# Key norms of half of the cached tiles beside the last tile but one

### Which function is being tuned?

```python
def expand_latent(c, w_kv_up, kn_nope_g):
    b, l = c.shape[:2]
    kv = (c @ w_kv_up).reshape(b, l, MLA_HEADS, QK_NOPE + V_DIM)
    return rmsnorm(kv[..., :QK_NOPE], kn_nope_g), kv[..., QK_NOPE:]

# sample frames: cache rows and new rows together
c_all = jnp.concatenate([cache_kv_latent, c_s], axis=1)
kr_all = jnp.concatenate([cache_k_rope, kr_s], axis=1)
kn_s, v_s = expand_latent(c_all, w_kv_up, kn_nope_g)
attn_s = attend_block(qn_s, qr_s, pos_s // CHUNK, kn_s, kr_all, v_s, k_chunk_s)
```

### What was edited?

For cached tiles 0 to 7, key product, square, sum and power now run beside tile 7, at places 3, 4, 6, 7, 9, 10, 11 and 12, all through one PSUM bank that the setup of the sample queries also uses. For cached tiles 8 to 15 they run beside tile 8, at every even place. The scores stay where they were. Two setup copies on ScalarE come earlier in its list. The eight powers beside tile 7 stand on GpSimd after `bonus` and before `receptance`.

```diff
--- before.py
+++ after.py
@@ -220,6 +220,8 @@
     sqs = [sqa, sqb]
     diag, pcs = (x.rearrange("p (f n) -> p f n", f=2) for x in (diag, pcs))
     sc = area[:, 0:CT * HQ].rearrange("p (t n) -> p t n", n=HQ)
+    AHEAD = (3, 4, 6, 7, 9, 10, 11, 12)
+    NA = len(AHEAD)
     TOP, SPREAD, MIXED, TURNED, HEADS, OUT = range(1, 7)
     banks_a, banks_b, bank_c = [pb[0], pb[4]], [pb[6], pb[7]], pb[5]
     groups = [(a, min(a + 4, CT + 1)) for a in range(0, CT + 1, 4)]
@@ -688,13 +690,12 @@
                     last = pe.transpose(pb[0][:, x * P:(x + 1) * P], wkv[:, h * P:(h + 1) * P], ident)
                 last.then_inc(s["wT_ps"], 1)
             elif i == 2:
-                pe.wait_ge(s["wT_ok"], 2)
-                pe.wait_ge(s["cache_in"], 96)
+                pe.wait_ge(s["sq_ok"], 2)
                 for x in range(CT // 4):
                     last = pe.transpose(pb[0][:, x * P:(x + 1) * P], krc[:, 4 * x:4 * x + 4, :].rearrange("p a d -> p (a d)"), ident)
                 last.then_inc(s["krT_ps"], 1)
             else:
-                pe.wait_ge(s["krT_ok"], 1)
+                pe.wait_ge(s["sq_ok"], 4)
                 for h in range(H):
                     w = slice(h * SAMPLE, (h + 1) * SAMPLE)
                     mm(pb[0][:, w], wT[0:NOPE, h, :], q_new[0:NOPE, h, :])
@@ -703,19 +704,37 @@
                     last = mm(pb[0][0:SAMPLE, w], k_new[:, h, :], q_new[:, h, :])
                 last.then_inc(s["qn_ps"], 1)
 
+        def key_forms(bank, k):
+
+            mm(bank[:, :], cT[:, k, :], wkv[:, :].rearrange("p (h n) -> p h n", h=H)[:, :, 0:NOPE]).then_inc(s["kn_ps"], 1)
+
         def sample_keys(t, k):
+
+            if t == LAST - 1 and k in AHEAD:
+                n = AHEAD.index(k)
+                if n == 0:
+                    pe.wait_ge(s["wT_ok"], 2)
+                    pe.wait_ge(s["cache_in"], 96)
+                elif n == 2:
+                    pe.wait_ge(s["krT_ok"], 1)
+                elif n == 4:
+                    pe.wait_ge(s["qa_ok"], 1)
+                    pe.wait_ge(s["new_ok"], 2)
+                else:
+                    pe.wait_ge(s["sq_ok"], n)
+                key_forms(pb[0], n)
             if t != LAST:
                 return
-            A, B = banks_a[k % 2], banks_b[k % 2]
+            B = banks_b[k % 2]
             if k == 0:
-                pe.wait_ge(s["qa_ok"], 1)
-                pe.wait_ge(s["new_ok"], 2)
                 pe.wait_ge(s["qr_ok"], 4)
-            elif k == 1:
-                pe.wait_ge(s["GKm_ok"], TILES)
-            else:
-                pe.wait_ge(s["sq_ok"], k - 1)
-            mm(A[:, :], cT[:, k, :], wkv[:, :].rearrange("p (h n) -> p h n", h=H)[:, :, 0:NOPE]).then_inc(s["kn_ps"], 1)
+            if k % 2 == 0:
+                n = NA + k // 2
+                if n == NA + 1:
+                    pe.wait_ge(s["GKm_ok"], TILES)
+                else:
+                    pe.wait_ge(s["sq_ok"], NA if n == NA else n - 1)
+                key_forms(banks_a[n % 2], n)
             if k < 2:
                 pe.wait_ge(s["D_ok"], LAST * n_lv + 1)
             else:
@@ -1053,13 +1072,20 @@
                 for r in (slice(0, 32), slice(64, 96)):
                     copy(qr[r, :], q_new[NOPE:, :, :].rearrange("p h n -> p (h n)")).then_inc(s["qr_ok"], 1)
 
+        def square(bank, n):
+            act.wait_ge(s["kn_ps"], n + 1)
+            if n >= 2:
+                act.wait_ge(s["red_ok"], n - 1)
+            act.activation(sqs[n % 2], bank[:, :], ACT.Square).then_inc(s["sq_ok"], 1)
+
         def sample_squares(t, k):
+            if t == LAST - 1 and k in AHEAD:
+                square(pb[0], AHEAD.index(k))
             if t != LAST:
                 return
-            act.wait_ge(s["kn_ps"], k + 1)
-            if k >= 2:
-                act.wait_ge(s["red_ok"], k - 1)
-            act.activation(sqs[k % 2], banks_a[k % 2][:, :], ACT.Square).then_inc(s["sq_ok"], 1)
+            if k % 2 == 0:
+                n = NA + k // 2
+                square(banks_a[n % 2], n)
             if k % 4 == 3:
                 i = k // 4
                 act.wait_ge(s["ct_ps"], i + 1)
@@ -1109,10 +1135,10 @@
             sample_squares(t, 2)
             lora_in(f)
             e_out(t, 1)
+            sample_setup(t, 1)
             sample_squares(t, 3)
             lora_out(f)
             piece(p, 1)
-            sample_setup(t, 1)
             sample_squares(t, 4)
             sigmoids(f)
             e_out(t, 2)
@@ -1120,11 +1146,11 @@
             key_squares(f)
             up_out(f)
             growth(f)
+            sample_setup(t, 2)
             sample_squares(t, 6)
             e_out(t, 3)
             sample_squares(t, 7)
             piece(p, 2)
-            sample_setup(t, 2)
             sample_squares(t, 8)
             e_out(t, 4)
             values_out(t)
@@ -1265,7 +1291,7 @@
             pool.memset(cn[:, :, KVL:], 1.0).then_inc(s["fill"], 1)
 
         def sample_norms(t, first, n):
-            if t != LAST:
+            if t != LAST - (first < NA):
                 return
             for k in range(first, first + n):
                 pool.wait_ge(s["ms_ok"], k + 1)
@@ -1301,10 +1327,10 @@
             sample_fill(t)
             lat_norms(f)
             level_mask(t, 2)
-            sample_norms(t, 0, 2)
+            sample_norms(t, NA, 2)
             mixes_r(f)
             level_mask(t, 3)
-            sample_norms(t, 2, 2)
+            sample_norms(t, NA + 2, 1)
             keys(f)
             mixes_v(f)
             level_mask(t, 4)
@@ -1313,7 +1339,8 @@
             products(f)
             square_x(t + 3)
             bonus(t)
-            sample_norms(t, 4, 12)
+            sample_norms(t, NA + 3, CT - NA - 3)
+            sample_norms(t, 0, NA)
             receptance(f)
             row_factor(t + 3)
             level_mask(f, 0)
@@ -1588,15 +1615,20 @@
             named(dve.tensor_copy(sc_new[0:SAMPLE, :], pb[0][0:SAMPLE, HQ:]), "new_ok", 2)
             named(dve.tensor_copy(mx, sc_new), "mx_ok", 1)
 
+        def key_means(n):
+            dve.wait_ge(s["sq_ok"], n + 1)
+            named(red(r8[:, n, :], heads(sqs[n % 2])), "red_ok", n + 1)
+            ts(r8[:, n, :], r8[:, n, :], 1.0 / NOPE, EPS, ALU.mult, ALU.add).then_inc(s["ms_ok"], 1)
+
         def sample_scores(t, k):
+            if t == LAST - 1 and k - 1 in AHEAD:
+                key_means(AHEAD.index(k - 1))
             if t != LAST:
                 return
-            if k < CT:
-                if k == 0:
-                    dve.wait_ge(s["st_kv"], kv_stored(TILES))
-                dve.wait_ge(s["sq_ok"], k + 1)
-                named(red(r8[:, k, :], heads(sqs[k % 2])), "red_ok", k + 1)
-                ts(r8[:, k, :], r8[:, k, :], 1.0 / NOPE, EPS, ALU.mult, ALU.add).then_inc(s["ms_ok"], 1)
+            if k == 0:
+                dve.wait_ge(s["st_kv"], kv_stored(TILES))
+            if k < CT and k % 2 == 0:
+                key_means(NA + k // 2)
             if k:
                 k, B = k - 1, banks_b[(k - 1) % 2]
                 dve.wait_ge(s["s_ps"], k + 1)
```

### Where does the old version spend its time?

The page is one execution under the profiler, slowest core; times in us unless marked ns, Lnnn a source line. Parts: engine busy times, 40 slices in busy tenths (PEclk is TensorE's granted clock), DMA queues, the critical chain, the costliest instruction groups (busy, mean ns, idle before and its releaser), DMA issues. The chain is left out here.

```text
span 1955.5 us, 33676 instructions
## 1 busy us (share of the span) xinstructions
PE 1831.9 (94%) x14303; PEld 1358.6 (69%) x14303; DVE 1006.0 (51%) x1742; ACT 362.8 (19%) x898; POOL 689.9 (35%) x495
## 2 busy tenths in 40 slices
PE   7899999999997796999989699999999999899998
PEld 4566666666665664555556588888888888688887
DVE  0677687787777785455332344443443343513522
ACT  0322332332333221334400110010111110000000
POOL 2553463464454353444500222111112221443522
PEclk9899999999998897999989899999999999899999
DMA  8333243243142004210041211111111111233431
GB/s 328 113 126 91 85 131 94 82 147 105 57 139 55 23 13 112 91 44 0 1 164 33 89 44 44 44 43 44 44 43 38 42 34 49 99 119 111 132 98 63
DMA packets 70615, 157.08 MB, mean 80 GB/s; under 512 B 19257, under 2 KB 47753, under 8 KB 66498
## 3 DMA queue, kind: packets, MB, share of 16 engines
q1 hardware_dynamic: 66578, 114.23, 18.4%
q10 hardware_dynamic: 3888, 40.70, 5.8%
HBM read 126.80 MB, written 20.44 MB: 75 GB/s over the span
## 5 line engine op out<-in xcount | busy, mean ns | idle before, releaser
L2251 PE MATMUL psum<-mixT,wA 128*128 128x264 f32 x1408 | 337.8, 388 | 6.3 <-DVE mixT L2441 4.8
L402 PE MATMUL psum<-wsl,xt 128*128 128x368 f32 x868 | 303.4, 489 | 5.2 <-ACT proj L878 4.1
L2251 PE MATMUL psum<-u_sum,wA 128*128 128x264 f32 x1232 | 298.9, 388 | 9.6 <-POOL wA L2391 9.6
L2251 PEld LDWEIGHTS psum<-mixT,wA 128*128 128x128 f32 x1408 | 269.0, 191 | 53.4 <-issue 5.3
L2251 PEld LDWEIGHTS psum<-u_sum,wA 128*128 128x128 f32 x1232 | 235.1, 191 | 50.1 <-POOL wA L2391 9.7
L402 PEld LDWEIGHTS psum<-wsl,xt 128*128 128x128 f32 x868 | 157.3, 193 | 99.6 <-issue 16.2
L2389 POOL TENSOR_TENSOR wA<-wA 128x512 f32<-128x512 f32 x22 | 27.9, 1268 | 401.4 <-DMA wA<-in_w_gate 203.8
L2251 PE MATMUL psum<-hid,wA 128*128 128x264 f32 x528 | 121.5, 386 | 2.1 <-DVE hid L2509 1.5
L2251 PEld LDWEIGHTS psum<-hid,wA 128*128 128x128 f32 x528 | 100.2, 190 | 19.9 <-issue 2.8
L2234 PE MATMUL psum<-mixT,wo 128*128 128x352 f32 x336 | 104.6, 476 | 6.8 <-PEq L2572 4.6
L2234 PEld LDWEIGHTS psum<-mixT,wo 128*128 128x128 f32 x336 | 66.1, 197 | 44.9 <-issue 8.8
(11 more groups left out here) (360 smaller groups left out, 2874.7 us busy)
## 6 DMA issues: line engine op xcount, KB each, us to landing
wsl<-in_w_in ACTq DMA_DIRECT2D x27, 1472.0 KB, 6.4
wA<-in_w_down SPq DMA_DIRECT2D x32, 704.0 KB, 4.1
wA<-in_w_gate SPq DMA_DIRECT2D x22, 512.0 KB, 4.4
wA<-in_w_up SPq DMA_DIRECT2D x22, 512.0 KB, 4.5
mixed<-proj SPq DMA_DIRECT2D x8, 784.0 KB
xt<-in_x_tiles SPq DMA_DIRECT2D x9, 512.0 KB, 4.1
wsl<-in_w_in SPq DMA_DIRECT2D x3, 1472.0 KB, 11.5
out_y<-hid SPq DMA_DIRECT2D x1, 4224.0 KB, 12.0
```

What stands on the lines that cost most here:

```text
L402: return pe.matmul(out, lhsT, rhs, start=start, stop=stop)
L2251: ins = pe.matmul(pb[bank][:, 0:NW], left(k), right(k), start=first and k == 0, stop=k == depth - 1, skip_group_check=not first)
```

### How long did it take before?

| what | before |
|---|---|
| median of 3 runs | 1953.09 us (1951.73 to 1956.72) |
| profiled execution, its own time | 1957.24 us |
| span of its profile | 1955.5 us |
| TensorE busy, matmuls | 1831.9 us, 94% |
| VectorE busy | 1006.0 us, 51% |
| ScalarE busy | 362.8 us, 19% |
| GpSimd busy | 689.9 us, 35% |
| mean granted TensorE clock | 0.973 |

### What happened to the run time?

Change in run time: +0.65%.

| | before | changed |
|---|---|---|
| median of 6 runs each | 1952.84 us (1948.64 to 1957.86) | 1965.35 us (1963.55 to 1968.98) |
| ratio, 95% interval | | 1.0065 [1.0049, 1.0081] |
| profiled execution, its own time | 1957.24 us | 1963.55 us |
| its span | 1955.5 us | 1961.8 us |
| tile 7, first level product to first level product of tile 8 | 70.08 us | 85.29 us |

The changed kernel is slower. One execution of a later run, of the kernel with all three orders changed, took 4699.98 us without a cause on record; the ratio of that run leaves it out.

The account below looks back on a forecast made before the run. The prediction took TensorE's queue to bound the last tile, and the chain between in-order engines the last tile but one. With 20 us lost and 10 won, it forecast 1963 us, range 1956 to 1970.

Parts of the forecast that it names:

- The last tile gains 10 us: Last tile: eight key products at 1.12 us leave, 9 us in all, and the last score stops waiting; 10 us won.
- Products one and two with a square ahead of the low-rank copy: 4 us: Tile 7: key products one and two and the square stand ahead of the low-rank copy and sigmoids; 4 us lost.
- The third product waits for the rope-key copy: 3 us: Tile 7: key product three waits for the rope-key copy and holds the fourth level; 3 us lost.
- The fifth product waits for the query copies, and with the sixth costs 4 us: Tile 7: product five waits for the query copies ahead of the absorb products; with product six, 4 of 5 us lost.
- Products seven and eight and a square ahead of the decay exponentials: 3.5 us: Tile 7: products seven and eight, and the eighth square (0.6 us) ahead of the decay exponentials; 3.5 us lost.
- Three sums on VectorE's path: 2.5 us: Tile 7: three sums on VectorE's path, estimated at 0.8 us each; 2.5 us lost.
- The receptance product behind the powers: 3 us: Tile 7: the receptance product stands behind eight powers of 1.63 us and holds the transposes; 3 us lost.
- Tile 7 loses 20 us in all: Tile 7: sum of all the predicted losses there, 20 us.
- The named way to the other side: Tile 7's idle time swallows the products, denser work lifts its clock, last tile keeps 10 us: 1943 us; faster, chance 0.10.

Follow-up runs that it names:

- the kernel with all three orders changed: Changed kernel with query copies first on VectorE, last two powers behind the receptance product, rope keys before the up-projection; 1957.52 us, ratio 1.0010 against the kernel before.

### Why was the prediction right, and where its sizes were off?

The main cause: eight key products with their squares, sums and powers went from a tile where TensorE's list was full to one where a chain between in-order engines set the time, and there, at three places, a moved instruction that waits for a late input stands in an engine's list ahead of the work that the chain needs next: on TensorE the third product waits for the rope-key copy and the fifth for the query copies, and on GpSimd the receptance product stands behind the powers. The longest of these waits is the fifth product's for the query copies, 7.11 and 6.48 us of TensorE's time in two profiles. With nothing changed but the order at those three places the kernel took 1957.52 us against 1955.31 us before, a ratio of 1.0010 [0.9995, 1.0024], where the change as made gave 1.0065 [1.0049, 1.0081] and, measured again, 1.0057 [1.0040, 1.0075]. In a profile of the repaired order tile 7 (the tile that received the work) took 74.70 us instead of 85.29 and 82.95. Even there the moved work costs tile 7 about what it saves in tile 8, so no gain was measured. No run has these orders in the kernel before, so it is not shown whether two of them would also gain something without the moved work.

The forecast was 1963 us, 10 us over the kernel before; 1965.35 us was measured, 12.5 us over it. Its direction and mechanism held; its sum came out through errors that partly cancel. Each kernel was profiled twice. The table has, for points of tile 7, the microseconds from the tile's start in the first and in the second profile, and the loss of the changed kernel in each pair:

| up to | kernel before | changed | loss added since the point above |
|---|---|---|---|
| third level's end products | 21.69, 20.27 | 24.34, 21.72 | 2.65, 1.45 |
| fourth level's end products | 30.34, 28.32 | 35.30, 32.67 | 2.31, 2.90 |
| first state product | 46.69, 44.66 | 57.49, 56.03 | 5.84, 7.02 |
| second state product | 53.89, 49.11 | 63.50, 62.04 | -1.19, 1.56 |
| start of tile 8 | 70.08, 63.50 | 85.29, 82.95 | 5.60, 6.52 |

- *The last tile gains 10 us.* Over-sized. Tile 8 and the end of the sample queries together went from 85.8 to 77.7 us in one pair and from 85.7 to 79.5 us in the other: 6 to 8 us. The term priced a product at its modelled 1.12 us; the matmul behind it starts after 0.97 us. The last score, credited with 1 us for no longer waiting for a fresh power, brought 1.4 us: TensorE's wait for the running maxima, which end with that score, fell from 3.32 to 1.92 us. In the first pair a part of tile 8 fell to the low clock (0.73 over its first 4.9 us, 1.00 before), which the term did not count; in the second pair the clock of tile 8 was 0.97 in both kernels, and what took the rest there stays open. The rest of the phase stayed as it was, 23.8 and 23.6 us before, 23.0 and 24.0 us after.
- *Products one and two with a square ahead of the low-rank copy: 4 us.* Over-sized: 2.7 and 1.5 us. The squares stood in time that ScalarE spent waiting, and TensorE waited for the copy behind them for 0 and 0.34 us. In the second pair a wait of 0.77 us, which TensorE had there before the change, took up a part of the products.
- *The third product waits for the rope-key copy: 3 us.* Right: 2.73 us of waiting, 2.3 to 2.9 us of loss. With the copy moved ahead of the up-projection the wait was gone and the fourth level 2.8 us earlier, but most of that was taken by the waits behind it.
- *The fifth product waits for the query copies, and with the sixth costs 4 us.* The place was right, the size too small: 5.8 and 7.0 us, part of it the sums on VectorE that were priced apart. The forecast counted 5 us of waiting from the old start of the absorb products (the matmuls that stand behind the fifth product and feed the state). The copies themselves came later, 50.2 us into the tile instead of 45.1, because VectorE was already late, and the product then ran at the low clock, 2.05 us. With the copies moved ahead of keys and queries the wait fell to 3.19 us and the kernel to 1960.38 us.
- *Products seven and eight and a square ahead of the decay exponentials: 3.5 us.* This step failed: -1.2 and 1.6 us from the first to the second state product. That stretch had a granted clock of 0.52 in one profile of the kernel before and 1.00 in the three others; the same work took 7.20 us there and 4.45 us in the other profile of that kernel, which hides the added products in the first pair. The square held the exponentials for 0.5 us, which falls into the next stretch: they began 0.60 us after the second state product instead of 0.10.
- *Three sums on VectorE's path: 2.5 us.* Under-sized as far as the rows tell: in a profile of the changed kernel the sums ahead of the key updates, the queries and the second state outputs took 0.80, 1.85 and 0.92 us of VectorE's list, 3.6 us in all. No run moves them alone, so what they cost the tile is not shown apart from the waits around them.
- *The receptance product behind the powers: 3 us.* The mechanism is right: TensorE waited 2.30 and 3.21 us for it, and with the last two powers behind it the stretch from the second state product to tile 8 was 3.9 and 3.0 us shorter than in the two profiles of the change as made. The whole stretch lost 5.6 and 6.5 us, the rest with the square, a sum on VectorE and transposes at the low clock.
- *Tile 7 loses 20 us in all.* 15.2 and 19.5 us. The forecast was read from one execution of the kernel before, in which tile 7 took 70.08 us; another took 63.50 us. This scatter of 6.6 us is as large as several of the terms.

The named way to the other side, idle time that swallows the products while denser work lifts the clock, did not happen: the clock of tile 7 was 0.80 and 0.81 after the change, 0.78 and 0.87 before it.

The Trainium skill, in "PSUM — Partial Sum Buffer", section "Engine vs sequencer instructions", says that the queues of ScalarE, VectorE and GpSimd are strict first-in, first-out, and that matmuls start and complete in program order. The trace agrees: behind the fifth product's 7.11 us the absorb products waited too, though their last input, a copy on ScalarE, had ended 8.4 us before they ran (649.10 and 657.54 us in the profile).

### What carries over to other kernels?

Before moving work into another stage's idle time, look up for each moved instruction when its last input lands and which instructions it will stand ahead of; idle time that an engine spends waiting in a chain costs least to use behind the instruction that the chain needs next. A moved instruction of a few columns can hold a stage through a third engine's list, as the powers did, so follow the order on every engine it touches. Where a stage runs partly at the low clock, read it in two profiles before pricing terms of a few microseconds.

### What did the runs show of the hardware?

VectorE's small scaling of the sums takes 0.17 us in most places but 1.22 us at one place in tile 7, where GpSimd's product ran beside it and ended at 648.73, as VectorE's did at 648.76. At another place it took 1.01 us and ended at 628.91, and GpSimd's product beside it at 628.88. The timeline of the changed kernel, VectorE and then GpSimd in tile 7, and the same line of VectorE on its own:

```profile
647.54 1.22 DVE L1621 TENSOR_SCALAR wsl<-wsl 128x8 f32<-128x8 f32 x1
...
647.46 1.27 POOL L1268 TENSOR_TENSOR tmp<-mixed,vec 128x512 f32<-128x512 f32 x1
...
664.49 0.17 DVE L1621 TENSOR_SCALAR wsl<-wsl 128x8 f32<-128x8 f32 x1
```

So at these two places the moved sums cost more than their length elsewhere says. The Trainium skill, in "SBUF — State Buffer", section "SBUF: two separate sides", says that VectorE and GpSimd share a pair of ports that whichever starts first holds for a whole instruction, where VectorE's instruction is in a mode that uses two ports or has two inputs in SBUF. The common end agrees with that, as GpSimd's product began first (647.46 against 647.54); no run here shows the mode of VectorE's instruction or separates this from other causes.
